# Splitting each gate and up product of the first feed-forward into two of 256 moving columns

### What is the reference?

```python
D_FF = -(-(8 * D_MODEL) // (3 * 256)) * 256      # 2816
def rms_norm(x, g):
    x32 = x.astype(jnp.float32)
    y = x32 * lax.rsqrt(jnp.mean(x32 * x32, axis=-1, keepdims=True) + RMS_EPS)
    return (y * g.astype(jnp.float32)).astype(x.dtype)
# with x normed: gate, up = split(x @ w_gu);  x + (silu(gate) * up) @ w_down
```

### What was edited?

`Dense` gets a number of pieces; `ff_gu0` alone is made with two, all other stages with one. With two, the tokens are cut in halves of 256. The three products of all 8 blocks are made for the first half of the tokens, then all of them again for the second half, into the other half of the same bank. The number of products of a tile goes from 24 of 512 moving columns to 48 of 256. Each has its own load of the 128 x 128 weight block. The waits for single blocks stand in the first half only. The signal after the tile, the steps that take it out, the chunks and their loads are as before.

```diff
-        for b in blocks:
+        width = SEQ // self.pieces
+        for p, b in itertools.product(range(self.pieces), blocks):
             kt = sum(self.sizes[:part]) + b
-            if n <= (1 if self.lead else 0) and self.ready is not None:
+            if p == 0 and n <= (1 if self.lead else 0) and self.ready is not None:
                 self.ready(pe, kt)
-            at = b * self.together + j
+            at, r = b * self.together + j, slice(p * width, (p + 1) * width)
             first, last = kt == 0, kt == sum(self.sizes) - 1
-            nc.tensor.matmul(out, k.wlo[:, chunk.slot, at, :], self.x_hi(kt), start=first, stop=False)
-            nc.tensor.matmul(out, k.whi[:, chunk.slot, at, :], self.x_lo(kt), start=False, stop=False)
-            ins = nc.tensor.matmul(out, k.whi[:, chunk.slot, at, :], self.x_hi(kt), start=False, stop=last)
+            nc.tensor.matmul(out[:, r], k.wlo[:, chunk.slot, at, :], self.x_hi(kt)[:, r], start=first, stop=False)
+            nc.tensor.matmul(out[:, r], k.whi[:, chunk.slot, at, :], self.x_lo(kt)[:, r], start=False, stop=False)
+            ins = nc.tensor.matmul(out[:, r], k.whi[:, chunk.slot, at, :], self.x_hi(kt)[:, r], start=False, stop=last)
...
         gu = Dense(self, f"ff_gu{layer}", lambda k: hi[:, k, :], lambda k: lo[:, k, :], steps, ready=self.stream_ready,
-                   scale=self.scale(), beside=beside)
+                   scale=self.scale(), beside=beside, pieces=2 if layer == 0 else 1)
```

More of the change, by code:

```diff
@@ L15 @@
+import itertools
 import math
@@ L138, in __init__ @@
                  between=None, evict_first=False, lead=0, trail=None, trail_from=0, trail_free=None, second=True, scale_at=0,
-                 halved=(), beside_first=(), split_last=False):
+                 halved=(), beside_first=(), split_last=False, pieces=1):
+        self.pieces = pieces
         self.trail_from, self.trail_free, self.split_last = trail_from, trail_free, split_last
```

### What did one profiled run look like?

One profiled execution on the slowest core, in us unless ns is written; L12 is line 12 of the kernel. 1 busy time (PEld: TensorE's weight loads), 2 busy tenths in 40 slices (PEclk: granted clock), 3 DMA queues, 4 the chain that ended last, 5 costly groups with the idle time before them and its releaser, 6 DMA issues.

```text
span 1933.0 us, 25271 instructions
## 1 busy us (share of the span) xinstructions
PE 1910.9 (99%) x9688; PEld 1508.1 (78%) x9688; DVE 1056.5 (55%) x2005; ACT 769.1 (40%) x1407; POOL 353.2 (18%) x443
## 2 busy tenths in 40 slices
PE   9999999999999999999999999999999999999998
PEld 7887778888777668768888888888766788888886
DVE  4567644444699755475544443343777555444323
ACT  4343434433354554474322222232566442222213
POOL 0640000001130761062000000040266310000002
PEclk9999999999999999999999999999999999999999
DMA  9452324442423223313333333365100133333232
GB/s 206 133 174 66 101 89 149 152 142 76 111 66 88 76 56 87 93 50 88 98 99 98 98 93 99 92 182 170 36 2 2 45 98 98 100 97 99 99 98 77
DMA packets 297246, 187.67 MB, mean 97 GB/s; under 512 B 32543, under 2 KB 274719, under 8 KB 296870
## 3 DMA queue, kind: packets, MB, share of 16 engines
q1 hardware_dynamic: 288958, 168.02, 30.7%
q10 hardware_dynamic: 8168, 18.03, 2.4%
HBM read 183.79 MB, written 17.96 MB: 104 GB/s over the span
## 4 chain that ended last, share of the span: by engine, by line
PE 90%; DVE 6%; ACT 2%; issue 1%; DMA 1%; POOL 0%; ACTq 0%; SPq 0%; DVEq 0%
PE banks L298 21%; PE banks L299 21%; PE banks L300 21%; PE banks L2033 4%; PE banks L2002 4%; PE banks L2016 4%; PE banks L600 2%; PE banks L598 2%; PE banks L599 2%; PE banks L412 2%; PE banks L414 2%; PE banks L413 2%; PE banks L950 1%; DVE idx_score L1216 1%; PE banks L958 1%
## 5 line engine op out<-in xcount | busy, mean ns | idle before, releaser
L2399 DVE TENSOR_TENSOR wlo<-raw,whi 128x1024 fp32r<-128x1024 f32 (+1 forms) x281 | 361.5, 1288 | 322.7 <-ACT whi L2390 322.2
L298 PE MATMUL banks<-xs,wlo 128*128 128x512 f32 x1336 | 533.0, 399 | 0.1
L300 PE MATMUL banks<-xs,whi 128*128 128x512 f32 x1336 | 521.5, 390 | 0.0
L299 PE MATMUL banks<-xs,whi 128*128 128x512 f32 x1336 | 521.4, 390 | 0.0
L2390 ACT ACTIVATE whi<-raw 128x1024 fp32r<-128x1024 f32 (+1 forms) x281 | 293.1, 1045 | 248.7 <-PE banks L300 100.6
L298 PEld LDWEIGHTS banks<-xs,wlo 128*128 128x128 f32 x1336 | 251.3, 188 | 60.6 <-issue 7.4
L299 PEld LDWEIGHTS banks<-xs,whi 128*128 128x128 f32 x1336 | 251.5, 188 | 53.8 <-issue 3.3
L300 PEld LDWEIGHTS banks<-xs,whi 128*128 128x128 f32 x1336 | 251.3, 188 | 53.2
L524 POOL TENSOR_TENSOR squares<-squares,x_tmp 128x512 f32<-128x512 f32 x35 | 46.9, 1341 | 685.3 <-ACT x_tmp L516 685.3
L2128 POOL TENSOR_SCALAR prob<-prob,long_stat,gt_s 128x512 f32<-128x512 f32 (+3 forms) x128 | 76.5, 607 | 125.1 <-DVE long_stat L2076 125.1
L2963 ACT ACTIVATE a_hi<-ff_tmp 128x512 fp32r<-128x512 f32 x44 | 27.8, 632 | 166.1 <-DVE ff_tmp L2962 166.1
(11 more groups left out here) (402 smaller groups left out, 3217.6 us busy)
## 6 DMA issues: line engine op xcount, KB each, us to landing
raw<-in_ffn_w_gu SPq DMA_DIRECT2D x88, 512.0 KB, 3.8
raw<-in_e_w_in SPq DMA_DIRECT2D x56, 512.0 KB, 3.9
raw<-in_ffn_w_down SPq DMA_DIRECT2D x38, 512.0 KB, 3.5
s_skew<-s_bias ACTq DMA_DIRECT2D x6, 2560.0 KB
raw<-in_o_w_in SPq DMA_DIRECT2D x21, 512.0 KB, 4.0
raw<-in_e_w_out SPq DMA_DIRECT2D x16, 512.0 KB, 3.9
raw<-in_b_w_in SPq DMA_DIRECT2D x15, 512.0 KB, 3.9
raw<-in_a_w_qkv SPq DMA_DIRECT2D x10, 512.0 KB, 4.0
```

The costliest lines, as they stand in the source:

```text
L298: nc.tensor.matmul(out, k.wlo[:, chunk.slot, at, :], self.x_hi(kt), start=first, stop=False)
L299: nc.tensor.matmul(out, k.whi[:, chunk.slot, at, :], self.x_lo(kt), start=False, stop=False)
L300: ins = nc.tensor.matmul(out, k.whi[:, chunk.slot, at, :], self.x_hi(kt), start=False, stop=last)
L2399: self.nc.vector.tensor_tensor(self.wlo[:, chunk.slot, 0:chunk.blocks, :], self.raw[:, chunk.slot, 0:chunk.blocks, :], hi.bitcast(F32), AL ...
```

### How fast was the old version?

| | |
|---|---|
| time, median of 2 runs | 1933.16 us (1933.13 to 1933.19) |
| span of the profiled execution | 1933.0 us |
| granted TensorE clock, mean over the span | 0.998 |
| PE busy | 1910.9 us, 99%, 9688 instructions |
| PEld busy | 1508.1 us, 78% |
| DVE, ACT, POOL busy | 1056.5, 769.1, 353.2 us |

### Did it help?

The edit cost 0.75% of the run time.

The changed kernel takes 1947.53 us (median of 2, 1947.48 to 1947.57) against 1933.16: ratio 1.0075, 95% interval 1.0045 to 1.0104. That is a small loss of 14.4 us, under 2%. The profiled execution took 1947.48 us, with a span of 1945.7, so a time is 1.8 us longer than its span. The profiled execution of the kernel before, with its span of 1933.0, will then have taken about 1934.8 us (an estimate), and not the median of 1933.16, beside which its span was set ahead of the prediction.

A forecast was written before the change was run, and what follows sets the result against it. PE's sequence of products was taken to bound `ff_gu0`. The profiled 1933.0 us plus 14.1 for 1056 more instruction surpluses, 0.16 to the median and a tenth for the entry gave 1947.4 us, range 1929.5 to 1961.

The forecast's parts named there:

- PE bounds the stage: In `ff_gu0` PE is busy for all 240.27 us and other engines wait, so longer product time is paid in full.
- The surplus of 13.4 ns: Time of each 512-column `ff_gu0` product beyond 213.3 ns streaming; taken as per instruction, 14.1 us more in all; chance 0.54.
- The first rival: Surplus in `ff_gu0` goes with the columns: a pair stays at 226.7 ns, 0 us, 1933.2 us; chance 0.23.
- The load stays hidden: In `ff_gu0` a weight load follows a load after 111 ns, under the 120.1 ns product, 9 ns to spare.
- The second rival: Stream and load in `ff_gu0`, 107 against 111 ns, mesh poorly: 128 ns a product, +31.8 us, 1965 us; chance 0.12.
- The third rival: Load in `ff_gu0` not hidden: +158 us, over 2% from 131.7 ns load to load; 0.10 with half pace or starved instructions.
- half pace for narrow fp32r: Narrow products in `ff_gu0` take two cycles a column: 433 ns a pair, +217 us, 2151 us; within the shared 0.10.
- The entry: At the start of `ff_gu0` PE reaches activation block 7 about when DVE has written it; costs 0 to 0.2 us.
- The sum: A `ff_gu0` pair takes 240.1 instead of 226.7 ns, times 1056 is 14.1 us; with entry and median shift 1947.4 us.

### Why was the prediction right?

- **PE bounds the stage, so its products are paid in full.** Shown by the window after: no engine but PE changed, and the stage's 14.14 us are the kernel's 14.4 us, as near as two runs of each can say.
- **The surplus of 13.4 ns is the instruction's.** This was the step that decided. It was argued from plain float32 products, where only 3 ns were to be seen, and from fp32r products of one width. The widths 320 and 384 show it directly: 13.3 to 13.6 ns from 256 to 512 columns. Forecast 120.1 ns a product, measured 120.0. The instruction here is a product with its own load; no run has an fp32r product without one, so which of the two brings the surplus isn't shown.
- **The first rival (surplus by column) had 0.23 and was no phantom.** A slower pace for all columns exists on this chip, as the bf16 reads with a step show with 4.5%. It just isn't what fp32r does. The argument from float32 rows could not have excluded it. That the forecast came out within 0.2 us is in part luck: the 13.4 ns were measured, but that all of it belongs to the instruction was carried over from products with less than a quarter of the surplus, at 0.54.
- **The load stays hidden, 111 ns under 120.** Right: the four-piece run puts the chain at 111.7 ns, 8 ns under the product. The second rival's poor meshing did not come: 120 ns in the middle of the stage and 120.0 in its mean. The third rival's chain of 131.7 ns and its half pace for narrow fp32r are excluded down to 128 columns, and instructions kept up with a product and a load every 112 ns for 470 us, where the changed kernel asks for them every 120 ns.
- **The entry.** Forecast PE at block 7 2.52 us into the stage and 0 to 0.2 us lost; it lost 0.14.
- **The sum.** 14.1 us and a tenth; measured 14.14 us in the stage. The pair's 13.3 ns times 1056 is 14.0, the entry is the rest. The sum started from the span of the profiled execution and went to the median by adding 0.16 us. Span and median belong to executions that differ by the clock early on, but the sum ends at the median before plus 14.2 us all the same, so nothing hangs on it.
- **Open:** what in an fp32r product takes the 13.3 ns. It isn't a change of weights (the same weights twice cost the same). Half the load's length and half the rows written gave nothing back, which speaks against both, but that run has 3.3 ns of its own that nothing explains. With both operands bf16 the part that goes with the instruction is only about 2 ns, and the recorded load goes from 188 to 96 ns with it. Whether the moving or the stationary operand's type makes it wasn't tried.

### What carries over to other kernels?

Where PE has no gaps, count products, not only columns. Each product takes the larger of two times: its columns with its surplus (here 13.3 ns with fp32r), or the load chain (here 111.7 ns). So cutting a moving operand in two costs one more surplus as long as both pieces are wide, and more once a piece is under the load chain. To find whether such a surplus belongs to the instruction or to the columns, two widths of the same operand type are needed; rows of another type give the direction at best. And a matmul's or a load's recorded duration says nothing of its rate: loads recorded with 190 ns each could start every 112.

### What did the runs show of the hardware?

- fp32r products with their own 128 x 128 load: columns / 2.4 + 13.3 ns between starts from 256 to 512 columns, 111.5 to 111.7 ns at 192 and 128.
- bf16 operands read with a step of two: 224.8 ns for 512 columns and 113.3 for 256; a constant moving operand with its values side by side: 215.7 and 109.1. Recorded bf16 loads: 96 to 98 ns.
- Transposes of 4 columns with a load of 4 rows each: 66 ns from one to the next.
- fp32r loads of 64 stationary columns are recorded with 134 ns instead of 188, but the 512-column products that use them came 3.3 ns slower, not faster.
